# Eight single weight tiles instead of four at the end of the weight stream of a decoder layer

## The edit

The last eight tiles are loaded one by one instead of the last four: the four down tiles of segment 4 come as singles too. The wait on the load four places before, instead of three, holds for the last five tiles instead of the last three. To have semaphores for the second halves of two more places, three semaphores of VectorE's own steps go away: those steps count on `dve_steps` and on `ln_steps`.

```diff
 N_SINGLE = sum(kind == "w" for kind, _ in SINGLES)
-LATE = N_ALL - 4
+LATE = N_ALL - 8
...
             for at, (kind, t) in enumerate(LOADS):
                 if at >= WINDOW_FROM:
-                    sp.wait_ge(*landed(*LOADS[at - (LATE_AHEAD if t > LATE else AHEAD)]))
+                    sp.wait_ge(*landed(*LOADS[at - (LATE_AHEAD if t > LATE + 2 else AHEAD)]))
...
-        sc_steps = sem("sc_steps")
+        dve_steps = sem("dve_steps")
...
-        mixed = sem("mixed")
...
-        unfold_steps = sem("unfold_steps")
...
-                step(v.tensor_scalar(cv[:, :], prod[:, 2:N68], col(C_SW, c), None, ALU.mult), sc_steps)
+                step(v.tensor_scalar(cv[:, :], prod[:, 2:N68], col(C_SW, c), None, ALU.mult), dve_steps)
...
-                step(v.tensor_tensor(sg_lru[:, k, :], sg_lru[:, k, :], quarter(bank, T66, k1 - k0), ALU.mult), mixed)
+                step(v.tensor_tensor(sg_lru[:, k, :], sg_lru[:, k, :], quarter(bank, T66, k1 - k0), ALU.mult), dve_steps)
...
-                step(v.tensor_tensor(dst, dst, over_k(rstd[:, :], FOLD), ALU.mult), unfold_steps)
+                step(v.tensor_tensor(dst, dst, over_k(rstd[:, :], FOLD), ALU.mult), ln_steps)
```

More of the change, by code:

```diff
@@ L1248, in short_conv @@
                 dve.wait_ge(x_read, c + 1)
-                step(v.tensor_tensor(prod[:, :], xs[:, c % 2, 0, :], xs[:, c % 2, 1, :], ALU.mult), sc_steps)
-                step(v.tensor_scalar(cv[:, :], prod[:, 2:N68], col(C_SW, c), None, ALU.mult), sc_steps)
+                step(v.tensor_tensor(prod[:, :], xs[:, c % 2, 0, :], xs[:, c % 2, 1, :], ALU.mult), dve_steps)
+                step(v.tensor_scalar(cv[:, :], prod[:, 2:N68], col(C_SW, c), None, ALU.mult), dve_steps)
                 for k in (1, 2):
                     step(v.scalar_tensor_tensor(cv[:, :], prod[:, 2 - k:N68 - k], col(C_SW + 8 * k, c), cv[:, :], ALU.mult,
-                                                ALU.add), sc_steps)
+                                                ALU.add), dve_steps)
                 v.tensor_tensor(sco[:, c, T66], cv[:, :], xs[:, c % 2, 2, 2:N68], ALU.mult).then_inc(sco_ready, 1)
@@ L1344, in _ @@
                 dve.wait_ge(tile_done, N_SCO + 4 * k + 4)
-                step(v.tensor_tensor(sg_sc[:, half_of(k), :], sg_sc[:, half_of(k), :], quarter(B_SCO[k], T66), ALU.mult), mixed)
+                step(v.tensor_tensor(sg_sc[:, half_of(k), :], sg_sc[:, half_of(k), :], quarter(B_SCO[k], T66), ALU.mult), dve_steps)
             for (k0, k1), bank in zip(MERGED, (*B_LO, B_LO_LAST)):
@@ L1395, in unfold @@
                 f = ps[:, B_FOLD[i], 0:FOLD * N68].rearrange("p (c t) -> p c t", t=N68)
-                step(v.tensor_copy(folded[:, :, :], f[:, :, N66:N68]), unfold_steps)
+                step(v.tensor_copy(folded[:, :, :], f[:, :, N66:N68]), ln_steps)
                 for c in range(FOLD):
                     ins = v.scalar_tensor_tensor(dst[:, c, :], mean[:, :], folded[:, c, 0:1], f[:, c, 0:N66], ALU.mult, ALU.subtract)
-                step(ins, unfold_steps)
-                step(v.tensor_tensor(dst, dst, over_k(rstd[:, :], FOLD), ALU.mult), unfold_steps)
+                step(ins, ln_steps)
+                step(v.tensor_tensor(dst, dst, over_k(rstd[:, :], FOLD), ALU.mult), ln_steps)
                 for c in range(FOLD):
```

## What the kernel has to compute

```python
proj = x @ w_in                                        # 1024 x 7168, split in 7
u = causal_dwconv(lru_in, lru_conv_w) + lru_conv_b
h = rg_lru(u, w_rgate, b_rgate, w_igate, b_igate, lam) # linear scan over positions
y_lru = (gelu(lru_gate) * h) @ w_lru_out
y_sc = (sc_b * causal_dwconv(sc_c * sc_h, sc_conv_w)) @ w_sc_out
merged = sigmoid(g_lru + b0) * y_lru + sigmoid(g_sc + b1) * y_sc
x = layer_norm(ALPHA * x + merged @ w_mix_out)
...                                                    # cross-attention over 256 memory tokens
x = layer_norm(ALPHA * x + att @ w_xo)
gate = causal_dwconv(x @ w_ffn_gate, ffn_conv_w) + ffn_conv_b     # 1024 x 3072
ffn = (gelu(gate) * (x @ w_ffn_up)) @ w_ffn_down
x = layer_norm(ALPHA * x + ffn)
```

## Where the time went without the edit

| what | value |
|---|---|
| time, median of 3 runs (range) | 319.11 us (318.72 to 319.54) |
| time of the profiled execution | 317.47 us |
| its span, slowest core (all cores) | 315.6 us (314.0 to 315.6) |
| PE, PEld, DVE, ACT busy | 94%, 78%, 45%, 41% of the span |
| DMA | 101.70 MB, mean 322 GB/s |
| chain that ended last | DMA 88%, SyncE's queue 8% |

### Profiler output for the unedited kernel

One profiled execution on the slowest core, in us unless ns is written; L12 is line 12 of the kernel. 1 busy time (PEld: TensorE's weight loads), 2 busy tenths in 40 slices (PEclk: granted clock), 3 DMA queues, 4 the chain that ended last, 5 costly groups with the idle time before them and its releaser, 6 DMA issues.

```text
span 315.6 us, 10179 instructions; the slowest of 8 cores (314.0 to 315.6 us)
## 1 busy us (share of the span) xinstructions
PE 295.8 (94%) x4592; PEld 247.2 (78%) x4592; DVE 143.3 (45%) x304; ACT 130.4 (41%) x243; POOL 12.6 (4%) x42
## 2 busy tenths in 40 slices
PE   8899999999999988899999997999999999997783
PEld 7588888888888887899999897999966757766341
DVE  2667367879778767721471243102614022120203
ACT  4624857777787476501171242021334132130310
POOL 0053000000000000000110000000200000000000
PEclk9899999999999999999999997999999999998998
DMA  7999999999999999999999999999999999999991
GB/s 206 313 330 347 336 338 302 316 336 344 349 339 338 342 345 337 342 343 295 330 348 326 342 339 339 343 341 342 337 332 332 331 337 323 334 319 345 319 296 36
DMA packets 16606, 101.70 MB, mean 322 GB/s; under 512 B 1842, under 2 KB 2226, under 8 KB 6067
## 3 DMA queue, kind: packets, MB, share of 16 engines
q1 hardware_dynamic: 16272, 99.87, 95.0%
q10 hardware_dynamic: 292, 1.19, 1.2%
HBM read 100.79 MB, written 0.26 MB: 320 GB/s over the span
## 4 chain that ended last, share of the span: by engine, by line
DMA 88%; SPq 8%; DVE 1%; issue 1%; PE 1%; DVEq 0%
DMA ring<-in_stream 65%; DMA over_mem<-in_stream 12%; DMA more<-in_stream 9%; SPq L559 7%; DMA more<-in_single 2%; SPq L564 1%; PE ps L896 0%; SPq L556 0%; DVE stats L1491 0%; SPq L578 0%; DVE dev L1500 0%; DVE dev L1508 0%; DVEq L224 0%; PE ps L936 0%; PE ps L937 0%
## 5 line engine op out<-in xcount | busy, mean ns | idle before, releaser
L602 PEld LDWEIGHTS ps<-xw,ring 128*64 128x64 f32 x1536 | 46.7, 137 | 6.0 <-issue 6.0
L602 PE MATMUL ps<-xw,ring 128*64 128x68 f32 x1536 | 48.8, 224 | 1.0 <-issue 1.0
L602 PE MATMUL ps<-act,ring 128*64 128x68 f32 x1344 | 46.6, 225 | 1.5 <-DVE act L1337 0.9
L602 PEld LDWEIGHTS ps<-act,ring 128*64 128x64 f32 x1344 | 42.6, 137 | 5.5 <-issue 3.4
L622 PE MATMUL ps<-x_hi,lw_hi 128*128 128x512 f32 x64 | 26.6, 416 | 1.3 <-DVE lw_lo L1208 1.3
L623 PE MATMUL ps<-x_lo,lw_hi 128*128 128x512 f32 x64 | 25.6, 400 | 0.0
L624 PE MATMUL ps<-x_hi,lw_lo 128*128 128x512 f32 x64 | 25.4, 397 | 0.0
L608 PE MATMUL ps<-act,ring 128*128 128x68 f32 x192 | 24.0, 278 | 0.0
L608 PEld LDWEIGHTS ps<-act,ring 128*128 128x128 f32 x192 | 22.3, 191 | 0.9
L1240 DVE SCALAR_TENSOR_TENSOR u<-ps,par,u 128x511 f32<-128x511 f32 (+2 forms) x24 | 17.9, 747 | 3.5 <-ACT u L1015 2.9
L1472 DVE TENSOR_SCALAR gs<-gs,edge 128x8 f32<-128x8 f32 x6 | 1.4, 232 | 35.5 <-ACT gs L1142 35.5
(11 more groups left out here) (228 smaller groups left out, 488.9 us busy)
## 6 DMA issues: line engine op xcount, KB each, us to landing
ring<-in_stream SPq DMA_DIRECT2D x61, 1024.0 KB, 9.6
more<-in_stream SPq DMA_DIRECT2D x10, 1024.0 KB, 9.0
over_mem<-in_stream SPq DMA_DIRECT2D x10, 1024.0 KB, 9.3
ring<-in_single SPq DMA_DIRECT2D x18, 512.0 KB, 18.2
ring<-in_xt SPq DMA_DIRECT2D x3, 512.0 KB, 7.4
more<-in_single SPq DMA_DIRECT2D x3, 512.0 KB, 8.0
ring<-in_gates SPq DMA_DIRECT2D x2, 512.0 KB, 17.6
mem_t<-in_memt ACTq DMA_DIRECT2D x1, 1024.0 KB, 12.6
```

Source lines behind the costliest of these rows:

```text
L602: ins = mm(o[c:c + COLS], w[:, c:c + COLS], rhs, start=first, stop=last)
```

## Measured

Change in run time: +0.55%.

| what | before | with the change |
|---|---|---|
| median of 11 runs each | 319.54 us | 321.18 us |
| range of these runs | 318.62 to 320.17 us | 319.90 to 322.98 us |
| ratio | | 1.0055, 95% interval 1.0040 to 1.0071 |

The kernel is slower by 0.4 to 0.7%, about 1.6 us. The forecast was 318.8 us with a range up to 320.0 us. The profiled execution took 322.98 us and is the longest of the eleven, so its span must not be set against the median. It is also thin over the long middle: from 20 to 290 us seven of its cores read at 333 GB/s, where before the eight read at 335 or 336.

A forecast was written before the change was run, and what follows sets the result against it. The prediction took the weight stream to bound the kernel where the change acts; more even landings (0.2 to 0.5 us) less shorter pieces (perhaps 0.1 us) gave 319.1 - 0.3 = 318.8 us, range 317.8 to 320.0 us.

The forecast's parts named there:

- the stream, and not TensorE, sets the end: Where the change acts, the weight stream sets the time; the chain of waits runs through transfers until 307.55 us.
- the finer grain: Starting TensorE on segment 4's down tiles one tile earlier only moves its gaps; counted as zero.
- the extra issues, smaller pieces and merged semaphores: Four more issues of some 0.3 us, hidden in SyncE's waits; shorter pieces on 2.1 MB, perhaps 0.1 us; merged semaphores zero.
- so less lies in the queues and the landings should be a little more even: At the stream's end, three tiles issued later leave less queued and make landings more even, saving 0.2 to 0.5 us.
- on the landing of the same bytes: At the stream's end, the last tile is issued on the landing of the same bytes as before the change.
- The strongest way to the other side: With 1.5 to 2 MB under way, engines run dry; last 10 us some 10% slower, 320.1 us; chance of slower 0.16.

## Looking back

### Why the prediction was wrong

The main cause: SyncE counts loads, not bytes. A wait "until the load three places before has landed" kept 3 MB under way while the loads were pairs, and with single tiles in the list it keeps 2 MB at the same place. That is too little: between 296 and 302 us DMA engines run out of work. Their busy share there fell from 1.00 to 0.78, the mean of the cores, which is 1.3 us without work (0.4 us on the least touched core, 2.8 us on the worst); the median rose by 1.6 us, ratio 1.0055 (1.0040 to 1.0071). It was shown from both sides. With the last eight tiles single as in the change, but each issued on its old landing, the share was 1.00 again and the ratio 1.0002 (0.9986 to 1.0019). With the kernel before, pairs and all, and only its last loads issued no earlier than the change issues them, some of them a little later, the ratio was 1.0076 (1.0058 to 1.0093).

Point by point, with the last eight tiles of the stream called first to eighth:

- **That the stream, and not TensorE, sets the end, was right but for one core.** The chain of waits goes through transfers to the landing of one of the last tiles, at 307.1 us before and 310.2 us after, on the mean of the eight cores. On the slowest core of the profile after, it was the landing of the sixth of the eight tiles, at 310.60 us, and TensorE then took 4.86 us for the last three, at half its clock.
- **That the finer grain is worth zero agrees with the runs.** Eight singles issued on the old landings gave 1.0002. A small gain that the costs of the next point cancel is not ruled out.
- **That the extra issues, smaller pieces and merged semaphores cost about 0.1 us** holds within the interval of that run, 0.5 us down and 0.6 us up; no run shows the 0.1 us by itself. The issues are two more and not four, as two pairs became four singles, and the last four tiles were single already.
- **The step that failed: three of the old four tiles are issued later, "so less lies in the queues and the landings should be a little more even", with 0.2 to 0.5 us saved.** Less in the queues saved nothing. With these three and the fourth of the eight tiles waiting as in the change, and the second and third issued on their old landings, the ratio was 1.0015 (1.0001 to 1.0028), which is 0.5 us lost. And the step looked at the old four tiles alone: it left out that the second, third and fourth of the eight are issued later as well, each by one landing of a pair. Putting the second and third back filled most of the hole, from a share of 0.78 to 0.96, and took most of the loss away, from 1.0055 to 1.0015. After the change TensorE waited 1.97 us on core 0 and 1.48 us on core 7 for the fifth of the eight tiles. The prediction had also taken it as settled that the last tile is issued "on the landing of the same bytes". So it is, but that landing itself came later: the last tile was issued at 304.97 instead of 303.56 us on the slowest core of each profile, and 2.3 us later on the mean of the eight cores (304.96 against 302.67 us).
- **The strongest way to the other side was the right mechanism** ("some DMA engines run dry while the slowest still works", with 1.5 to 2 MB under way), and too small: it gave about 1 us, from a stream 10% slower for 10 us, where the median rose by 1.6 us. The mean share of the engines alone says 1.3 us, and the time is that of the slowest of eight cores, which differ. Its weight was too low as well: 0.16 for slower against 0.32 for faster.

What could have been counted beforehand is the bytes. Before the change, three pairs went out from 287.3 to 293.8 us on core 7, 3 MB were under way, and the share was 0.90 or more in each of the six microseconds from 296 us. The change has 2.5 MB under way at that place and then 2 MB; with half a megabyte more at either time the share was 0.96. How much would be enough could not be read from the trace before. Three pairs at 335 GB/s take 3 x 1.05 MB / 335 GB/s = 9.4 us, and loads of a pair took 9.1 to 9.9 us from issue to landing on core 7, but the two agree for a full queue of any length, as a load waits there for all that lies ahead of it. That 3 MB is enough and 2 MB is not is known from the runs alone.

The engines don't finish together either. With the change the share on core 7 was 0.12 in the microsecond of the landing that SyncE waited for (298 to 299 us), and 0.14 in the part of it before that landing. So the work of about two of 16 engines was left, and the next issue for all waited for it. The Trainium skill, "DMA: Bandwidth & Descriptors", section "Why a DMA increments its semaphore by 16 and not by 1", says that a DMA runs on up to 16 engines that finish independently, and that only the full count means that all has landed. The trace agrees as far as a mean of the 16 can: 1.9 engines' worth of work at 298 to 299 us, and the pair down at 298.43 us.

A second loss comes on top on some cores. In the profile of the change core 0, which ends last, does its last 24 matmuls in 4.86 us, where core 1 does as many in 3.09 us: 1.77 us more, with a granted clock of 0.50 from 308 to 314 us, its lower level of 1.2 GHz, after a hole of 1.97 us in TensorE's work. The Trainium skill, "TensorE: Matmul & The Clock Gate", Part 1, describes such a gate, which is released by activity and closes without it. The trace of this core agrees, with a granted clock of 1.00 up to 308 us and 0.50 from there. That the wait alone brought the clock down is not shown: on a core of the run with pairs and late loads TensorE waited 1.97 us too, and the granted clock stayed at 1.00.

The clock isn't the main cause. Cores 3, 5 and 7 of the profile of the change have a full clock from 302 us to 314 us and spans of 319.4, 318.7 and 318.0 us, against 314.1, 314.0 and 315.4 us before. The clocks of all the runs say the same. In the kernel before with its last loads held back, the mean span of the cores rose from 315.0 to 317.0 us, while their mean clock fell from 0.989 to 0.987; 0.002 of 316 us is 0.6 us of TensorE's full-speed work, an estimate of the most that it can have cost a core. The slowest core of a run had a mean clock of 0.989 there, on the average of the runs, against 0.983 in the kernel before on the same chip, so it was not slowest by its clock. In the eleven runs of the change it was 0.984. How much of the 1.6 us comes from the clock beyond these bounds stays open; no run kept the clock up with the hole in place. Why some engines lag behind the others is open too, as the views show only the mean of the 16.

### What to carry to other kernels

When loads of one stream change size, recount the window in bytes at every issue: a look-back in loads that kept the stream full with large pieces keeps only half as much under way where all of them are halved (here, with one pair left among them, 2 MB instead of 3 MB). Keep the bytes under way that a run has shown to be enough, at every issue and not only at the last; one wait on the whole load holds back the work of all 16 engines until the last of them is done. And test a change of grain with the issue moments held fixed first, as here it then showed nothing won or lost by over 0.2%.

### What the runs showed of the hardware that was not expected

- The 16 DMA engines of a core drift far apart on an evenly cut stream. On core 7, which has the deepest hole, the share was 0.14 from 298.00 to 298.43 us, although a pair that had not landed and the two singles behind it, 2 MB, had been issued. So by the mean share most engines had done their part of all of it.
- A drained engine does not come back at once: after the issue at 298.45 us the share was 0.11, 0.49, 0.80 and 1.01 in the microseconds from 299, 300, 301 and 302 us. So on this core the hole cost the lag of the slowest engines and then some 2 us more.
- Half a megabyte held back for one landing is much: issuing the second and third of the eight single tiles one landing earlier took the ratio from 1.0055 to 1.0015.
